# Moving the state-space parameter precompute from before the scan rounds to before the gate projections

## The chip, the cores and the metric

One Trainium2 chip, all 8 cores. Each core runs the same program on its own 1280 tokens; no data passes between cores. The metric is device time in microseconds (us) of the slowest core, for one execution of the whole layer.

## The reference, cut to what matters

One layer of a hybrid trunk, on 32 context sequences of 256 tokens and 2 latent sequences of 1024, width 2048. The parts that count here:

```python
proj = xm @ p['w_in']                      # -> u | q | k | v | g_s | g_a
# for each of 2 directions d, 64 groups, 64 complex states:
lam_bar = exp(lam * dt)                    # ssm_discretize
b_bar = ((lam_bar - 1.0) / lam)[..., None] * bmat
h = ssm_scan(ug, lam_bar, b_bar, h0, reverse=(d == 1))
y = y + real(einsum('gcp,btgp->btgc', cmat, h))
z = gelu(y); z = z * sigmoid(z @ p['w_glu'])
merged = sigmoid(g_s) * (z @ p['w_ssm_o']) + sigmoid(g_a) * (o @ p['w_attn_o'])
x = x + g1 * (merged @ p['w_out'])         # o is windowed attention over q, k, v
x = x + g2 * conv_ffn(rmsnorm(x) * (1 + sc2) + sh2)
```

What is computed from the parameters alone (`lam`, `dt`, `bmat`) depends neither on the tokens nor on the projections.

## The kernel before

The kernel is written against a small helper class `Prog`. Each operation is given to one engine (PE, ACT, DVE, POOL, or SP for transfers) with the names of what it reads and writes. Within an engine the instructions run in the order in which they are written; between engines `Prog` adds the waits that the names call for. A read waits for the last write of that name; a write waits for the last write and for all reads since. `P.barrier()` makes the next instruction of each engine wait for everything before it. Nothing else schedules the work.

Stages, in order: modulation vectors and first norm; `wqk`, `wgs`, `wga` projections (`linear_fm`), `wv` and `wu` projections; rotary and attention; the state-space part; the merge and `wout`; feed-forward up; feed-forward down; final norm. Barriers stand after the first norm, after `wu`, after attention, after the precompute and after the scan rounds.

**Projections.** `linear_fm` takes a weight matrix in blocks of 256 columns. A block is one transfer on POOL's queue (`wload`, L275), into one of three slots, and six output tiles on PE (L295, 16 matmuls each: per 128 columns two tiles of 512 tokens and one of 256). Tiles rotate through seven PSUM banks, 1 to 7; bank 0 holds the modulation sums. A tile is emptied by `epi_store`: for `wqk` a copy on DVE (L428), for the gates a sigmoid on ACT (L430), each into one of three staging buffers, from which SP stores it (L432) to `qk_T` or `sg_T` in HBM. Between gate blocks `mod_more(2)` runs two more blocks of `wmod` (L318), which use the same three slots.

**Precompute.** `ssm_pre(d)`, called for d = 0 and 1 after attention (L684 to L773 of the profile), makes from `ssmp` (lambda, log dt) and `ssmb` the tables that the rounds read: `small[d]`, 6976 numbers for each of 128 partitions. All its operations read and write one name, "sm", so that they form one chain. A pass has 20 small activations on ACT (L686, L689, L690, L708 x9, L710 x8), the rest is on DVE, mostly 128x64 numbers each. Ahead of it SP loads `ssmp`, `ssmc`, `dvec`, `bm`, `ssmb` (L239). Every DVE operation of it names `ssmp` and `ssmb` as read.

**Rounds.** 16 rounds (8 group blocks, 2 directions). `ssm_tables` on POOL (L828 on) and the first generators of `ssm_round` on DVE (L876 on) read "sm"; the transposes of u on PE (L859, L861) don't.

Of the kernel before, what the change touches and what calls it, by code (L numbers as in the profile page):

```python
# [9 lines left out]
ACT = mybir.ActivationFunctionType  # L10
# [13 lines left out]
PI = math.pi  # L24
# [159 lines left out]
def build(stop=None):  # L184
# [12 lines left out]
    act_T = scr("act_T", [DFF, NTOK], BF16)  # L197

    with ExitStack() as st:
# [78 lines left out]
        base_mark = off[0]  # L278

# [156 lines left out]
        linear_fm(xm3, "xm", "wqk", 16, 256, epi_store(qk_T, 0, None, "qk"), after_block=lambda: mod_more(1))  # L436
        linear_fm(xm3, "xm", "wgs", 16, 256, epi_store(sg_T, 0, ACT.Sigmoid, "sgs"), after_block=lambda: mod_more(2))
# [216 lines left out]
        sg_p = sgn[:, 0:1]  # L654
        sg_n = sgn[:, 1:2]
        small = {}
        for d in range(2):
            S = {}
            for nm in ("L7re", "L7im", "LCre", "LCim", "L7imS", "LCreS", "Ec8", "Es8"):
                S[nm] = alloc(512)  # L660
            S["Qc"] = alloc(5 * 64); S["Qs"] = alloc(5 * 64)
            S["Ba"] = alloc(1024); S["Bb"] = alloc(1024)
            for nm in ("rho", "pc8", "ps8"):
                S[nm] = alloc(64)
            small[d] = S
        mscr = off[0]
        ssmb = load_const("ssmb").rearrange("p (d a n) -> p d a n", d=2, a=2)
        SCR = {}
        for nm in ("dt", "th", "mg", "c", "s", "t1", "t2", "inv", "nre", "nim", "fre", "fim", "tmp"):
            SCR[nm] = alloc(64)  # L670
        SCR["Lpre"] = alloc(9 * 64); SCR["Lpim"] = alloc(9 * 64); SCR["Lnre"] = alloc(8 * 64); SCR["Lnim"] = alloc(8 * 64)
        SCR["pc"] = alloc(9 * 64); SCR["ps"] = alloc(9 * 64); SCR["rp"] = alloc(9 * 64); SCR["rn"] = alloc(8 * 64)
        tA = alloc(1024); tB = alloc(1024)
        def ssm_pre(d):
            S = small[d]
            S.update(SCR)
            kk = "sm"
            lamre = ssmp[:, d, 0, :]; lamim = ssmp[:, d, 1, :]; logdt = ssmp[:, d, 2, :]

            def dv(fn, S=S, kk=kk):  # L680
                P.op("dve", fn, reads=[kk, "ssmp", "ssmb", "sgn"], writes=[kk])

            def ac(fn, S=S, kk=kk):
                P.op("act", fn, reads=[kk, "ssmp"], writes=[kk])  # L684

            ac(lambda e, S=S, logdt=logdt: e.activation(out=S["dt"], in_=logdt, func=ACT.Exp))  # L686
            dv(lambda e, S=S, lamim=lamim: e.tensor_tensor(out=S["th"], in0=lamim, in1=S["dt"], op=ALU.mult))
            dv(lambda e, S=S, lamre=lamre: e.tensor_tensor(out=S["mg"], in0=lamre, in1=S["dt"], op=ALU.mult))
            ac(lambda e, S=S: e.activation(out=S["s"], in_=S["th"], func=ACT.Sin, scale=1.0 / 64))  # L689
            ac(lambda e, S=S: e.activation(out=S["c"], in_=S["th"], func=ACT.Sin, scale=1.0 / 64, bias=PI / 2))  # L690
            for it in range(6):
                dv(lambda e, S=S: e.tensor_tensor(out=S["t1"], in0=S["c"], in1=S["c"], op=ALU.mult))
                dv(lambda e, S=S: e.tensor_tensor(out=S["t2"], in0=S["s"], in1=S["s"], op=ALU.mult))
                dv(lambda e, S=S: e.scalar_tensor_tensor(out=S["s"], in0=S["c"], scalar=2.0, in1=S["s"], op0=ALU.mult, op1=ALU.mult))
                dv(lambda e, S=S: e.tensor_tensor(out=S["c"], in0=S["t1"], in1=S["t2"], op=ALU.subtract))
            pc = S["pc"].rearrange("p (k g) -> p k g", k=9); ps_ = S["ps"].rearrange("p (k g) -> p k g", k=9)
            rp = S["rp"].rearrange("p (k g) -> p k g", k=9); rn = S["rn"].rearrange("p (k g) -> p k g", k=8)
            dv(lambda e, pc=pc: e.memset(pc[:, 0, :], 1.0))
            dv(lambda e, ps_=ps_: e.memset(ps_[:, 0, :], 0.0))
            for k in range(1, 9):  # L700
                dv(lambda e, S=S, pc=pc, k=k: e.tensor_tensor(out=S["t1"], in0=pc[:, k - 1, :], in1=S["c"], op=ALU.mult))
                dv(lambda e, S=S, ps_=ps_, k=k: e.tensor_tensor(out=S["t2"], in0=ps_[:, k - 1, :], in1=S["s"], op=ALU.mult))
                dv(lambda e, S=S, pc=pc, k=k: e.tensor_tensor(out=S["tmp"], in0=pc[:, k - 1, :], in1=S["s"], op=ALU.mult))
                dv(lambda e, S=S, pc=pc, k=k: e.tensor_tensor(out=pc[:, k, :], in0=S["t1"], in1=S["t2"], op=ALU.subtract))
                dv(lambda e, S=S, ps_=ps_, k=k: e.tensor_tensor(out=S["t1"], in0=ps_[:, k - 1, :], in1=S["c"], op=ALU.mult))
                dv(lambda e, S=S, ps_=ps_, k=k: e.tensor_tensor(out=ps_[:, k, :], in0=S["t1"], in1=S["tmp"], op=ALU.add))
            for k in range(9):
                ac(lambda e, S=S, rp=rp, k=k: e.activation(out=rp[:, k, :], in_=S["mg"], func=ACT.Exp, scale=float(k)))  # L708
# [689 lines left out]
```

How the kernel before makes its waits and increments, by code:

```python
            def run(eng_name, eng):  # L135
                for waits, fn, (sk, inc) in self.ops[eng_name]:
                    for (wk, v) in waits:
                        eng.wait_ge(self._sem(wk), v)
                    ins = fn(eng)
                    ins.then_inc(self._sem(sk), inc)
                if eng_name == "sp":
                    for (wk, v) in final_waits:
                        eng.wait_ge(self._sem(wk), v)
```

## Time and profile before

| | |
|---|---|
| executions, us | 4390.03 and 4675.46, median 4532.75 |
| profiled execution, us | 4385.92 |
| span of its slowest core, us | 4384.4 (the eight cores: 4354.7 to 4384.4) |
| mean granted TensorE clock | 0.761 |
| busy share | PE 58%, DVE 39%, ACT 17%, POOL 13% |

The profile is that of the slowest core of one execution. "PEclk" is the granted clock as a share of 2.4 GHz: 1.00 is 2.4 GHz, 0.50 is 1.2 GHz. "Idle before" is the time in which an engine did nothing before an instruction, and behind the arrow stands what ended it. A share of busy time over the whole span is a mean over stages with different limits, so the stage table is the one to begin with. The span is cut there at the barriers and at the changes of stage: up to 224 us first norm, to 348 `wqk` and the first `wgs` block, to 784 the other gate blocks, to 931 `wv` and `wu`, to 1098 rotary, to 1426 attention, to 1615 precompute, to 2315 rounds, to 2885 merge and `wout`, to 3782 norm and up-projection, then down-projection and final norm.

### The profile page before, as it was taken

To read this page: it belongs to the slowest core of one execution; us is meant where nothing else is said; L and a number is where in the kernel's file an instruction comes from. 1 tells how busy PE (TensorE), PEld (TensorE's weight loads), DVE (VectorE), ACT (ScalarE), POOL (GpSimd) and SP (SyncE) were. 2 spreads that over 40 slices of the span, in tenths; PEclk is the share of its full clock that TensorE was granted. 3 is DMA by queue.
4 is the path that set the end of the run, shared out by engine and by line. 5 is a ranking of instruction groups with operands and counts; after the bars stand their busy time and mean duration, and the time that the engine had idled before them with its cause. 6 is when DMAs were issued, how large, how long until landed. Compare 5 with 4: busy or idle time off the path is not lost.

```text
span 4384.4 us, 45779 instructions; the slowest of 8 cores (4354.7 to 4384.4 us)
## 1 busy us (share of the span) xinstructions
PE 2539.2 (58%) x16016; PEld 1487.1 (34%) x16016; DVE 1721.9 (39%) x2400; ACT 759.7 (17%) x1362; POOL 582.3 (13%) x764
## 2 busy tenths in 40 slices
PE   1187676940444003434331877716999999599940
PEld 1143343840333002223220433303555555255520
DVE  0410000123565566677760321135777777300022
ACT  0301111100555012223220000022222222100012
POOL 0000000000000027667640230000000000000000
PEclk9698887975555555555555988857999999799975
DMA  9377666322000100000005555333333333445524
GB/s 177 77 150 156 155 150 149 75 74 81 13 19 13 48 0 7 7 7 13 7 7 98 159 144 131 102 117 69 66 62 66 58 76 76 112 110 118 113 79 134
DMA packets 144755, 358.90 MB, mean 82 GB/s; under 512 B 13680, under 2 KB 75504, under 8 KB 124656
## 3 DMA queue, kind: packets, MB, share of 16 engines
q0 software_dynamic: 24192, 170.93, 21.8%
q1 hardware_dynamic: 120336, 185.05, 13.1%
q8 instruction: 130, 2.13, 0.2%
q14 instruction: 97, 0.79, 0.1%
HBM read 450.50 MB, written 77.66 MB: 120 GB/s over the span
## 4 chain that ended last, share of the span: by engine, by line
PE 50%; DMA 18%; DVE 17%; issue 6%; ACT 5%; POOL 1%; DVEq 1%; SPq 1%; ACTq 0%; POOLq 0%
PE psbig L295 20%; PE psbig L1141 17%; DMA arena<-xT 3%; DMA arena<-qk_T 2%; DVE arena L939 2%; DMA arena<-wmod 2%; DMA arena<-x_T 2%; PE psbig L1071 2%; DMA arena<-wgs 2%; DVE arena L382 2%; ACT arena L397 1%; DVE arena L584 1%; PE psbig L1068 1%; DMA arena<-wga 1%; PE psbig L486 1%
## 5 line engine op out<-in xcount | busy, mean ns | idle before, releaser
L295 PE MATMUL psbig<-arena 128*128 128x512 bf16 (+1 forms) x5088 | 985.0, 357 | 352.7 <-DMA arena<-wglu 92.0
L295 PEld LDWEIGHTS psbig<-arena 128*128 128x128 bf16 x5088 | 502.6, 99 | 831.5 <-issue 445.5
L1141 PE MATMUL psbig<-arena 128*128 128x512 bf16 (+1 forms) x4224 | 763.7, 343 | 24.6 <-DMA arena<-wupa 24.6
L1141 PEld LDWEIGHTS psbig<-arena 128*128 128x128 bf16 x4224 | 407.9, 97 | 380.6 <-issue 27.8
L1087 DVE SCALAR_TENSOR_TENSOR arena<-psbig,arena 128x512 f32<-128x512 f32 (+1 forms) x96 | 63.6, 662 | 621.2 <-PE psbig L295 429.7
L378 PE MATMUL psbig<-arena 128*128 128x256 bf16 x240 | 52.9, 412 | 322.1 <-ACT arena L375 271.3
L1145 ACT ACTIVATE arena<-psbig,arena 128x1280 f32<-128x1280 f32 x88 | 125.1, 1421 | 600.5 <-PE psbig L1141 552.9
L375 ACT ACTIVATE arena<-arena 128x4096 bf16<-128x4096 f32 x15 | 54.1, 3608 | 966.5 <-DMA arena<-x_T 506.2
L1147 DVE SCALAR_TENSOR_TENSOR arena<-psbig,arena 128x1279 f32<-128x1279 f32 x88 | 136.4, 1551 | 185.0 <-ACT arena L1145 98.4
L462 DVE CAST arena<-arena 128x256 bf16<-128x256 f32 x10 | 3.0, 302 | 463.1 <-ACT arena L457 462.8
L621 PE MATMUL psbig<-arena 128*128 128x128 bf16 x400 | 55.3, 303 | 188.3 <-DVE arena L618 187.5
L378 PEld LDWEIGHTS psbig<-arena 128*128 128x128 bf16 x240 | 33.0, 142 | 341.1 <-issue 327.6
L946 PE MATMUL psbig<-arena 128*128 128x40 f32 x32 | 9.9, 410 | 232.5 <-POOL arena L944 232.5
L859 PE MATMUL psbig<-arena 128*128 128x128 bf16 x128 | 31.8, 248 | 191.4 <-DVE arena L773 190.9
L569 PE MATMUL psbig<-arena 128*128 128x384 bf16 x80 | 41.9, 524 | 165.6 <-issue 164.1
L1150 DVE SCALAR_TENSOR_TENSOR arena<-psbig,arena 128x1279 f32<-128x1279 f32 x88 | 135.8, 1543 | 0.0
L1155 DVE TENSOR_TENSOR arena<-arena 128x1279 f32<-128x1279 f32 x88 | 131.4, 1493 | 9.5 <-DVE arena L1153 0.5
L828 POOL COPY arena<-arena 128x64 f32<-128x64 f32 x16 | 18.5, 1156 | 872.0 <-DVE arena L773 780.4
L1153 DVE TENSOR_TENSOR arena<-arena 128x1279 f32<-128x1279 f32 x88 | 130.4, 1482 | 0.0
L966 PE MATMUL psbig<-arena 128*128 128x128 bf16 (+1 forms) x256 | 74.2, 296 | 90.3 <-DVE arena L955 90.3
L430 ACT ACTIVATE arena<-psbig 128x512 f32<-128x512 f32 (+1 forms) x96 | 50.4, 528 | 388.4 <-PE psbig L295 370.3
L970 ACT ACTIVATE arena<-psbig 128x512 bf16<-128x512 f32 x64 | 37.9, 593 | 426.8 <-PE psbig L968 425.6
(215 smaller groups left out, 3665.2 us busy)
## 6 DMA issues: line engine op xcount, KB each, us to landing
arena<-wmod POOLq DMA_DIRECT2D x48, 1024.0 KB, 17.0
arena<-wupa POOLq DMA_DIRECT2D x22, 1024.0 KB, 8.8
arena<-wupb POOLq DMA_DIRECT2D x22, 1024.0 KB, 8.9
arena<-wdown POOLq DMA_DIRECT2D x16, 1408.0 KB, 13.1
arena<-x_T SPq DMA_DIRECT2D x10, 2048.0 KB, 12.1
sg_T<-arena SPq DMA_DIRECT2D x64, 256.0 KB, 2.1
arena<-sg_T SPq DMA_DIRECT2D x64, 256.0 KB, 2.8
x_T<-arena SPq DMA_DIRECT2D x64, 256.0 KB, 2.0
```

Of the source, the lines that this page charges most:

```text
L295: P.op("pe", lambda e, ps=ps, wv=wv, k=k, mi=mi, t0=t0, n=n: e.matmul(ps[:, :n], lhsT=wv[:, k, mi * 128:(mi + 1) * 128], rhs=src_k(k)[:, t ...
L378: P.op("pe", lambda e, k=k: e.matmul(ps[:, :n], lhsT=ones_b, rhs=sq3[:, k, :], start=(k == 0), stop=(k == 15)), reads=["ones_b", ksq], wri ...
L382: P.op("dve", lambda e: e.tensor_tensor(out=xs3, in0=xs3, in1=rstd.unsqueeze(1).broadcast_to([128, 16, n]), op=ALU.mult), reads=[kx, krs], ...
L939: P.op("dve", lambda e, gl=gl: e.tensor_tensor_scan(out=vj(Vd)[:, gl, :], data0=vj(rhoM)[:, gl, :], data1=vj(Wd)[:, gl, :], initial=h0[:, ...
L966: P.op("pe", lambda e, o=o, gl=gl, c0=c0, c1=c1: e.matmul(o, lhsT=vj(Ah)[:, gl, c0:c1], rhs=v3g(PCst)[:, gl, :], start=False, stop=False), ...
L1071: P.op("pe", lambda e, k=k: e.matmul(psB[:, :n], lhsT=wAv[:, k, mi * 128:(mi + 1) * 128], rhs=osrc[:, k, t0:t0 + n], start=(k == 0), stop= ...
L1141: P.op("pe", lambda e, wv=wv, k=k, mi=mi, t0=t0, n=n, base=base: e.matmul(psbig[:, base + t0:base + t0 + n], lhsT=wv[:, k, mi * 128:(mi + ...
L1145: P.op("act", lambda e, hp=hp, acc=acc, cm=cm: e.activation(out=acc, in_=hp, func=ACT.Identity, scale=convw[:, 1, cm:cm + 1], bias=convb[: ...
L1147: P.op("dve", lambda e, hp=hp, tl=tl, cm=cm: e.scalar_tensor_tensor(out=tl[:, 1:NTOK], in0=hp[:, 0:NTOK - 1], scalar=convw[:, 0, cm:cm + 1 ...
L1150: P.op("dve", lambda e, hp=hp, tr=tr, cm=cm: e.scalar_tensor_tensor(out=tr[:, 0:NTOK - 1], in0=hp[:, 1:NTOK], scalar=convw[:, 2, cm:cm + 1 ...
L1153: P.op("dve", lambda e, acc=acc, tl=tl: e.tensor_tensor(out=acc[:, 1:NTOK], in0=acc[:, 1:NTOK], in1=tl[:, 1:NTOK], op=ALU.add), reads=["ac ...
L1155: P.op("dve", lambda e, acc=acc, tr=tr: e.tensor_tensor(out=acc[:, 0:NTOK - 1], in0=acc[:, 0:NTOK - 1], in1=tr[:, 0:NTOK - 1], op=ALU.add) ...
```

## The change

The precompute is written between the `wqk` and the `wgs` projection. Both directions use one buffer, `pers_tmp`, and after each pass SP stores it to a new scratch tensor in HBM, `sm_T[d]`. Where the precompute stood, SP loads the two tables back into SBUF, both under the name "sm". `ssmp` is loaded in both places (its initial states are read by the rounds), `ssmb` in the new place only. The barrier behind the precompute is gone. The body of `ssm_pre` is the same.

```diff
+    sm_T = scr("sm_T", [2, 128, 6976])
...
         linear_fm(xm3, "xm", "wqk", 16, 256, epi_store(qk_T, 0, None, "qk"), after_block=lambda: mod_more(1))
+        m_pre = off[0]
+        ssmp2 = load_const("ssmp").rearrange("p (d a g) -> p d a g", d=2, a=4)
+        ssmb = load_const("ssmb").rearrange("p (d a n) -> p d a n", d=2, a=2)
...
+        pers_tmp = alloc(NPERS)
+        def ssm_pre(d):
+            S = pers_views(pers_tmp)
+            S.update(SCR)
...
+        for d in range(2):
+            ssm_pre(d)
+            P.dma("sp", lambda e, d=d: e.dma_start(out=sm_T[d], in_=pers_tmp), reads=["sm"], writes=[("smT", d)])
+        off[0] = m_pre
         linear_fm(xm3, "xm", "wgs", 16, 256, epi_store(sg_T, 0, ACT.Sigmoid, "sgs"), after_block=lambda: mod_more(2))
...
         small = {}
         for d in range(2):
-            S = {}
...
-            small[d] = S
+            pbuf = alloc(NPERS)
+            P.dma("sp", lambda e, pbuf=pbuf, d=d: e.dma_start(out=pbuf, in_=sm_T[d]), reads=[("smT", d)], writes=["sm"])
+            small[d] = pers_views(pbuf)
...
-        ssmb = load_const("ssmb").rearrange("p (d a n) -> p d a n", d=2, a=2)
...
-        for d in range(2):
-            ssm_pre(d)
-        off[0] = mscr
-        P.barrier()
```

On ACT, behind the first norm (L375 to L397 before, L388 to L410 after), before:

```order
L375 ACTIVATE arena<-arena 128x4096
L380 ACTIVATE arena<-psbig 128x256
L397 ACTIVATE arena<-arena 128x256 x8
L430 ACTIVATE arena<-psbig 128x512 x2
L430 ACTIVATE arena<-psbig 128x256
```

and in the changed kernel:

```order
L410 ACTIVATE arena<-arena 128x256 x8
L472 ACTIVATE arena<-arena 128x64
L475 ACTIVATE arena<-arena 128x64
L476 ACTIVATE arena<-arena 128x64
L494 ACTIVATE arena<-arena 128x64 x9
L496 ACTIVATE arena<-arena 128x64 x8
L472 ACTIVATE arena<-arena 128x64
L475 ACTIVATE arena<-arena 128x64
L476 ACTIVATE arena<-arena 128x64
L494 ACTIVATE arena<-arena 128x64 x9
L496 ACTIVATE arena<-arena 128x64 x8
L443 ACTIVATE arena<-psbig 128x512 x2
```

The 20 activations of each pass (L472 to L496) now stand between the first norm and the first sigmoid of the gates (L430 before, L443 after).

On SP, at the end of the `wqk` stores and the start of the `sg_T` stores, with the semaphores waited for, before:

```order
L432 DMA qk_T<-arena 128x256 [waits sem_dve,dsem_sp_3]
L432 DMA sg_T<-arena 128x512 [waits dsem_sp_4,sem_act]
L432 DMA sg_T<-arena 128x512 [waits sem_act,dsem_sp_5]
L432 DMA sg_T<-arena 128x256 [waits sem_act,dsem_sp_6]
L432 DMA sg_T<-arena 128x512 [waits sem_act,dsem_sp_7]
```

and in the changed kernel:

```order
L445 DMA qk_T<-arena 128x256 [waits sem_dve,dsem_sp_3]
L240 DMA arena<-ssmp 128x512 [waits dsem_sp_4]
L240 DMA arena<-ssmb 128x4096 [waits dsem_sp_5]
L564 DMA sm_T<-arena 128x6976 [waits dsem_sp_6,sem_dve]
L564 DMA sm_T<-arena 128x6976 [waits dsem_sp_7,sem_dve]
L445 DMA sg_T<-arena 128x512 [waits dsem_sp_0,sem_act]
L445 DMA sg_T<-arena 128x512 [waits sem_act,dsem_sp_1]
```

Two loads and two stores now stand between the last store of `qk_T` and the first of `sg_T`; each of the two stores waits for DVE.

On SP behind the last attention store, in the changed kernel (before, `ssmb` stood in place of the two `sm_T` rows):

```order
L240 DMA arena<-ssmc 128x4096
L240 DMA arena<-dvec 128x64
L240 DMA arena<-bm 128x160
L786 DMA arena<-sm_T 128x6976
L786 DMA arena<-sm_T 128x6976 [waits dsem_sp_6]
```

The second load of `sm_T` waits for the first one's semaphore.

## Rows read from the trace of the kernel before

**Rows 1.** Stage table: window, its length, busy us (instructions) by engine, clock, DMA.

```profile
core 1: us, PE busy (x) PEld busy (x) DVE busy (x) ACT busy (x) POOL busy (x), PEclk, DMA share, GB/s
...
348.00:784.00 436.00, 314.79 (x2346) 170.42 (x2343) 0.00 (x0) 48.99 (x93) 22.81 (x44) 0.83 0.67 151
...
1426.00:1615.00 189.00, 0.00 (x0) 0.00 (x0) 110.56 (x398) 15.46 (x44) 0.00 (x0) 0.50 0.07 28
```

**Rows 2.** Timeline of PE around the first gate blocks: start, length, instruction, idle before.

```profile
291.31 17.47 PE L295 MATMUL psbig<-arena 128*128 128x512 bf16 x96 [0.57 <-DMA arena<-wqk]
...
328.81 19.21 PE L295 MATMUL psbig<-arena 128*128 128x256 bf16 x112 [3.32 <-DVE arena L428]
347.87 1.75 PE L318 MATMUL psbig<-arena 128*128 128x2 bf16 x64
359.88 19.67 PE L295 MATMUL psbig<-arena 128*128 128x512 bf16 x96 [10.27 <-DMA arena<-wgs]
```

**Rows 3.** Timeline of ACT through the precompute of both directions.

```profile
1529.34 0.26 ACT L686 ACTIVATE arena<-arena 128x64 f32<-128x64 f32 x1 [51.58 <-DVE arena L773]
...
1556.76 1.28 ACT L708 ACT_TABLE_LOAD   x1 [24.52 <-DVE arena L706]
1558.06 3.06 ACT L708 ACTIVATE arena<-arena 128x64 f32<-128x64 f32 x9
1561.21 2.71 ACT L710 ACTIVATE arena<-arena 128x64 f32<-128x64 f32 x8
```

**Rows 4.** Timeline of DVE and POOL: first and last of 398 instructions, first of the rounds.

```profile
1443.54 0.23 DVE L687 TENSOR_TENSOR arena<-arena 128x64 f32<-128x64 f32 x1 [19.36 <-DMA arena<-ssmb]
...
1615.00 0.23 DVE L773 TENSOR_TENSOR arena<-arena 128x64 f32<-128x64 f32 x1
1615.40 1.23 DVE L876 TENSOR_TENSOR arena<-arena 128x1024 f32<-128x1024 f32 x1 [0.17 <-DVE arena L773]
...
1615.56 1.16 POOL L828 COPY arena<-arena 128x64 f32<-128x64 f32 x1 [780.40 <-DVE arena L773]
```

**Rows 5.** SP's issues before the precompute, then the same transfers: KB, us to landing.

```profile
1428.72 0.34 SPq L239 DMA_DIRECT2D arena<-ssmp  x1
1429.11 0.42 SPq L239 DMA_DIRECT2D arena<-ssmc  x1
...
1430.51 1.00 SPq L239 DMA_DIRECT2D arena<-ssmb  x1
...
arena<-ssmc SPq DMA_DIRECT2D x1, 2048.0 KB, 8.5
arena<-ssmb SPq DMA_DIRECT2D x1, 2048.0 KB, 12.4
...
arena<-bm SPq DMA_DIRECT2D x1, 80.0 KB, 8.0
arena<-dvec SPq DMA_DIRECT2D x1, 32.0 KB, 8.3
```

**Rows 6.** DMA issues of the whole span: count, KB each, median us to landing.

```profile
sg_T<-arena SPq DMA_DIRECT2D x64, 256.0 KB, 2.1
...
arena<-xT SPq DMA_DIRECT2D x5, 2048.0 KB, 11.4
yT<-arena SPq DMA_DIRECT2D x5, 2048.0 KB, 8.7
...
o_T<-arena SPq DMA_DIRECT2D x8, 640.0 KB, 2.9
...
arena<-act_T SPq DMA_DIRECT2D x16, 320.0 KB, 17.5
sg_T<-arena SPq DMA_DIRECT2D x32, 128.0 KB, 1.9
...
kTo<-qk_T SPq DMA_DIRECT2D x1, 1280.0 KB, 15.0
```

**Rows 7.** Timeline of SP, DVE and ACT where the gate blocks begin.

```profile
343.19 0.79 SPq L432 DMA_DIRECT2D qk_T<-arena  x2
...
342.36 1.02 DVE L428 COPY arena<-psbig 128x512 f32<-128x512 f32 x2 [6.64 <-DMA qk_T<-arena]
...
343.77 1.28 ACT L430 ACT_TABLE_LOAD   x1 [122.25 <-PE psbig L295]
...
348.15 0.60 ACT L430 ACTIVATE arena<-psbig 128x512 f32<-128x512 f32 x1 [1.72 <-PE psbig L318]
348.63 0.53 POOL L275 DMA_DIRECT2D arena<-wgs  x1 [16.78 <-PE psbig L318]
```

**Rows 8.** Windows around the first `wgs` waits, columns as in the stage table.

```profile
343.00:348.00 5.00, 5.00 (x38) 3.03 (x36) 3.43 (x3) 2.65 (x4) 0.00 (x0) 1.00 0.49 183
...
353.00:358.00 5.00, 0.00 (x0) 0.00 (x0) 0.00 (x0) 0.00 (x0) 0.00 (x0) 0.50 0.98 158
...
359.00:365.00 6.00, 5.12 (x14) 1.90 (x15) 0.00 (x0) 0.00 (x0) 0.00 (x0) 0.55 1.03 160
365.00:373.00 8.00, 8.00 (x47) 4.35 (x45) 0.00 (x0) 1.58 (x3) 0.00 (x0) 1.00 0.97 236
```

More of the change, by code:

```diff
@@ L278, in build, with pers_views @@
         base_mark = off[0]
+        sg_p = sgn[:, 0:1]
+        sg_n = sgn[:, 1:2]
+        PERS = [("L7re", 512), ("L7im", 512), ("LCre", 512), ("LCim", 512), ("L7imS", 512), ("LCreS", 512), ("Ec8", 512), ("Es8", 512),
+                ("Qc", 320), ("Qs", 320), ("Ba", 1024), ("Bb", 1024), ("rho", 64), ("pc8", 64), ("ps8", 64)]
+        NPERS = sum(n for _, n in PERS)
+        def pers_views(buf):
+            out, o = {}, 0
+            for nm, n in PERS:
+                out[nm] = buf[:, o:o + n]
+                o += n
+            return out
         def linear_fm(src, src_key, wname, Kc, NB, epi, after_block=None, src_k=None):
@@ L436, in build @@
         linear_fm(xm3, "xm", "wqk", 16, 256, epi_store(qk_T, 0, None, "qk"), after_block=lambda: mod_more(1))
+        m_pre = off[0]
+        ssmp2 = load_const("ssmp").rearrange("p (d a g) -> p d a g", d=2, a=4)
+        ssmb = load_const("ssmb").rearrange("p (d a n) -> p d a n", d=2, a=2)
+        SCR = {}
+        for nm in ("dt", "th", "mg", "c", "s", "t1", "t2", "inv", "nre", "nim", "fre", "fim", "tmp"):
+            SCR[nm] = alloc(64)
+        SCR["Lpre"] = alloc(9 * 64); SCR["Lpim"] = alloc(9 * 64); SCR["Lnre"] = alloc(8 * 64); SCR["Lnim"] = alloc(8 * 64)
@@ L653, in build @@
         hfin4 = hfin.rearrange("p (d g q) -> p d g q", d=2, g=64)
-        sg_p = sgn[:, 0:1]
-        sg_n = sgn[:, 1:2]
         small = {}
         for d in range(2):
-            S = {}
[L659 to L664, printed above, removed]
-            small[d] = S
@@ L666, in build @@
-        mscr = off[0]
-        ssmb = load_const("ssmb").rearrange("p (d a n) -> p d a n", d=2, a=2)
[L668 to L673, printed above, removed]
```

191 lines of the change are left out of this document (95 added, 96 removed).

## The prediction

> **What bounds the kernel now.** I read the table by stage first [rows 1], then the pieces of it that the change touches. No single engine is the bound: the kernel is a row of stages that wait for each other at barriers. In 348 to 784 us (gate projections) PE is busy 315 of 436 us, and what it waits for is weights: after each block of 96 matmuls it idles about 10 us until the next `wgs` block lands [rows 2]. DVE and POOL do almost nothing there, and this is the room that the change wants to use. In 1426 to 1615 us the opposite holds: PE is busy 0.0 us, POOL 0.0 us, DVE runs 398 small instructions. This is `ssm_pre`, fully exposed. It divides [rows 3 to 5]: constants are requested from 1428.72, the first DVE instruction runs at 1443.54, the pass of direction 0 lasts until 1529.34 (85.8 us), that of direction 1 until the first instruction of the scan rounds at 1615.40 (86.1 us). Inside a pass the work is one chain, DVE to ACT to DVE: the ACT powers of direction 1 end at 1563.92, 34.6 us after its start, behind 24.5 us of waiting for DVE.
>
> **What the change removes.** The 172 us of passes leave this place. What stays is loading. From rows 5: `ssmc`, `dvec`, `bm`, `ssmb` (4208 KB) were issued from 1429.11 and the last landed at 1430.51 + 12.38 = 1442.9, 13.8 us; with about 2 us fixed (128 KB land in 1.9 us, rows 6) that is 4208 / 11.8 = 357 KB/us. A table buffer is 128 x 6976 x 4 bytes = 3488 KB, so 2 + 9.8 = 11.8, say 12 us alone. `ssmb` is not loaded here any more; the first table load queues behind 2160 KB: 1429.1 + 2 + 5648 / 357 = 1446.9. Both loads write the key "sm", so the second waits for the first: 1446.9 + 11.8 + 0.2 = 1458.9 for the first round's DVE and POOL work instead of 1615.4. The rounds need both directions' key, so nothing starts earlier but the small transposes of u. **Saved: 156.5 us.** Bounds: the fastest store row gives (640 - 256) KB / (2.9 - 2.1) us = 480 KB/us, a transfer of 8.9 us and a saving of 163.8; the slow row of `xT`, 11.4 us for 2048 KB, gives 31.4 + 19.4 us and a saving of 135.3 [rows 6].
>
> **What it adds, on the path.** The order of the queues decides, not the busy shares. On ACT, all 40 small activations of both passes now stand ahead of the first sigmoid that empties a gate bank. On SP, both stores to `sm_T` stand ahead of the first `sg_T` store. On PE nothing moves. So:
> - Seven banks rotate. At 343 us the last `wqk` copies leave DVE [rows 7], and the six tiles of the first `wgs` block fit in banks that those copies free, as before. The seventh tile (first of block two, PE start 359.88 [rows 2]) fits as well. The eighth needs a sigmoid.
> - DVE can start when `ssmp` and `ssmb` are in. SP is through its last `qk_T` store at 343.19 + 0.79 = 344.0 [rows 7]. Alone, 2304 KB would take 2 + 6.5 us: 353. But from 348.6 three weight loads keep the DMA engines 0.97 or more busy until 373, and only 0.49 of them are taken before [rows 7, 8]. The row of a large transfer in that neighbourhood is `kTo`, 1280 KB in 15.0 us [rows 6], which scaled gives 27 us: 371. I take 357, near the low end, since 4 us pass before the crowd.
> - Direction 0: 357 + 85.8 = 442.8. Direction 1 overwrites the same buffer, so it waits for the store: + 12 = 454.8. Direction 1: + 86.1 = 540.9.
> - Sigmoids can begin when the ACT powers of direction 1 end, at 454.8 + 34.6 = 489.4. Three staging buffers take three of them, PE does three more tiles, and stops again: the fourth sigmoid needs the first `sg_T` store, which SP issues only after the second `sm_T` store, and that one waits for the end of direction 1. It then lies behind 3488 KB in the same queue. The rows show what this does: `dvec`, 32 KB, landed after 8.3 us, behind `ssmc` with 8.5 [rows 5]. So 540.9 + 12 + 0.7 (one sigmoid, 0.60 [rows 7], and its release) = 553.6.
> - PE thus starts the fifth tile of block two at 553.6. Before, it did so 0.3 of a block before its end: 359.88 + 19.67 - 0.3 x 17.47 = 374.3. The late start is 179.3 us. After the idle time PE runs at 1.2 GHz: the block that began cold took 19.67 us, one that began warm 17.47 [rows 2], and the granted clock stood at 0.55 and then at 1.00 [rows 8]. Once more that is 2.2 us. **Added: 181.5 us.**
>
> Nothing prefetched in the stall shortens what follows: the three weight slots hold the running block and two `wmod` blocks, so the next `wgs` load is issued at the block's end as always. Later stages are the same instructions, shifted.
>
> Bounds of the added part. Low: start at 353, transfers of 8.9 us, and an `sg_T` store that overtakes (2.1 us): 353 + 85.8 + 8.9 + 86.1 + 2.1 + 0.7 = 536.6, so 164.5 us. High: start at 371, stores like `yT` (8.7 us for 2048 KB, so 14.8): 573.2, so 201.1 us.
>
> **Sum.** 4385.9 us is the profiled execution (span 4384.4 and 1.5 around it). 4385.9 - 156.5 + 181.5 = 4410.9, say 4411. With all low bounds 4385.9 + 0.7 = 4387, with all high ones 4385.9 + 65.8 = 4452. The two timed executions shown, 4390.03 and 4675.46, have their median at 4532.75; the sum belongs beside the lower one, which the profile is like.
>
> **Arbitration, from the notes.** No row shows how a large SP load shares the engines with POOL's weight loads. The Trainium skill (DMA: Bandwidth & Descriptors, Queues, rings and completion order) says that each DMA engine takes turns between queues, a packet at a time, so the load would run at about half rate in the crowd and not behind it; this speaks for 357 rather than for a start after 373, which would put 16 us on the sum.
>
> **Rivals.**
> - *Real overlap*: the passes vanish behind the gate matmuls, 4385.9 - 156.5 = 4229. For it speaks DVE's idle time of 436 us; against it that sigmoids and passes share ACT in program order. The Trainium skill (Perfetto Trace Analysis, Optimization Strategy) says that where regimes have different busiest engines, interleaving them may improve performance; by that rule this would be the outcome. It would need the passes to be interleaved with the gate tiles, and here they stand ahead of them. Chance 0.03.
> - *ACT is the only block*: were the `sg_T` stores not held up by SP, the sigmoids would drain from 489.4 (with a table load 1.3 and 0.6: 491.3) and PE would resume the eighth tile there instead of at about 365.5, 128 us late with the cold clock. 4385.9 - 156.5 + 128 = 4357. Against it: the store order on SP and only three staging buffers. Chance 0.06.
> - *Slow transfers, over 2% slower*: four transfers of 3488 KB lie one after another on the path, two each way, with all eight cores moving them at once. Each us more per transfer costs 4 us. Over 2% (88 us) is reached at 12 + (88 - 25) / 4 = 28 us each, 125 KB/us. For it speaks `act_T`, 320 KB in 17.5 us in a crowd [rows 6]; against it every large row without a crowd, the worst being 180 KB/us. It would give 4480 or so. Chance 0.06.
>
> **How the numbers follow.** The forecast has 0.85. About 2% is what a measurement of this kernel can tell from no change. Faster by over 2% (below 4298) is only the real overlap: 0.03. Slower (above 4474) is the slow transfer: 0.06. Same: 0.91. The range leaves out the three rivals (0.15) and almost nothing of the forecast: 4387 to 4452.
>
> **What would show it.** In the changed profile: PE idle from about 366 to 490 and again from about 502 to 553, the second gap ended by ACT L443 or its store; ACT's sigmoids in a group of three, then a gap until the second `sm_T` store has landed; the passes at 86 us each in 357 to 541; table loads of about 16 and 12 us between the last `o_T` store and the first POOL table instruction, some 30 us after it. Wrong would be: sigmoids running between the two passes, an `sg_T` store ahead of the second `sm_T` store, a transfer above 20 us, or a later stage whose length changes by more than 10 us.

## The result and the profile after

The change makes the kernel slightly slower. Median of the kernel after: 4419.64 us (eleven executions, 4414.19 to 4529.34); of the kernel before, on the same chip: 4393.51 us (ten executions, 4382.11 to 4675.46). The ratio is 1.0071, 95% interval 1.0059 to 1.0082, so some 31 us more (26 to 36). The upper ends of these spreads are executions in which one die ran at a lower clock; the ratios leave them out.

| us | before | after |
|---|---|---|
| median | 4393.51 | 4419.64 |
| span of the slowest core in the profiled execution | 4384.4 | 4426.0 |
| first instruction of the rotary stage, mean of 8 cores | 932.0 | 1118.8 (+186.8) |
| first table instruction of the scan rounds on POOL | 1608.7 | 1643.2 (+34.5) |
| first matmul of the up-projection | 2993.2 | 3027.6 (+34.5) |

Two steps add up to the difference: 186.8 us are lost up to the end of the projections, 152.3 us (186.8 - 34.5) are won back behind attention, and from there on all is shifted, by the same 34.5 us. By core the loss is between 168.3 and 200.9 us.

The head of the page, for the slowest core of the profiled execution:

```profile
span 4426.0 us, 45785 instructions; the slowest of 8 cores (4393.7 to 4426.0 us)
...
PE 2538.7 (57%) x16016; PEld 1489.0 (34%) x16016; DVE 1720.3 (39%) x2400; ACT 758.8 (17%) x1363; POOL 584.4 (13%) x764
...
L308 PE MATMUL psbig<-arena 128*128 128x512 bf16 (+1 forms) x5088 | 988.4, 357 | 549.9 <-ACT arena L443 174.4
```

The busy shares are those of before to a point, and would not show the change. The last row does: of the 549.9 us in which PE was idle ahead of a projection matmul, 174.4 us were ended by the sigmoids of L443. The table by stage says where. From here on rows are of core 1, the core that the rows of before are from, and this view has the columns of [rows 1]:

```profile
348.00:973.00 625.00, 318.03 (x2272) 169.19 (x2273) 113.84 (x399) 66.25 (x139) 21.09 (x40) 0.73 0.52 118
973.00:1119.00 146.00, 142.38 (x1187) 129.09 (x1184) 18.23 (x46) 15.94 (x43) 1.58 (x3) 1.00 0.21 45
1615.00:1651.00 36.00, 2.88 (x16) 1.60 (x16) 0.00 (x0) 2.03 (x5) 0.00 (x0) 0.50 0.77 285
```

The gate blocks took 436 us with 315 us of PE [rows 1]; they now take 625 us with 318 us of PE. DVE's 114 us stand in the stage, as the change wants it, but most of them not beside PE's work: PE waits through them. Behind attention 36 us are left of 189 us, filled with transfers (285 GB/s). The timeline of PE shows the wait in one view, to be set beside [rows 2]:

```profile
358.00 5.09 PE L308 MATMUL psbig<-arena 128*128 128x512 bf16 x16 [13.55 <-DMA arena<-wgs]
490.31 10.70 PE L308 MATMUL psbig<-arena 128*128 128x512 bf16 x48 [127.22 <-ACT arena L443]
553.88 7.87 PE L308 MATMUL psbig<-arena 128*128 128x512 bf16 x32 [52.88 <-ACT arena L443]
```

One tile of block two (16 matmuls), 127 us of nothing, three tiles, 53 us of nothing, two tiles: a block that took 19.67 us [rows 2] takes 203.8 us. ACT, in the same stretch, shows what each of the two waits was for:

```profile
382.84 1.28 ACT L494 ACT_TABLE_LOAD   x1 [24.75 <-DVE arena L492]
...
453.18 0.26 ACT L472 ACTIVATE arena<-arena 128x64 f32<-128x64 f32 x1 [63.19 <-DMA sm_T<-arena]
...
485.54 2.71 ACT L496 ACTIVATE arena<-arena 128x64 f32<-128x64 f32 x8
488.27 1.28 ACT L443 ACT_TABLE_LOAD   x1
489.56 1.36 ACT L443 ACTIVATE arena<-psbig 128x512 f32<-128x512 f32 x3
553.14 1.36 ACT L443 ACTIVATE arena<-psbig 128x512 f32<-128x512 f32 x3 [62.21 <-DMA sg_T<-arena]
```

Read it downwards. The second pass starts when the first `sm_T` store has landed (63.19 us of idle time ended by it). Its last powers are L496; the first three sigmoids follow within 2 us, behind a table load. The fourth waits 62.21 us for the `sg_T` store that frees its staging buffer. Why that store is so late stands on SP's queue:

```profile
339.24 0.39 SPq L240 DMA_DIRECT2D arena<-ssmp  x1
339.73 0.39 SPq L240 DMA_DIRECT2D arena<-ssmb  x1
442.03 98.56 SPq L564 DMA_DIRECT2D sm_T<-arena  x2
540.74 17.96 SPq L445 DMA_DIRECT2D sg_T<-arena  x9
```

SP stands for 98.56 us at the two table stores: the second waits for the end of the second pass. The first `sg_T` store is issued at 540.74. The length of the transfers is read from the chain of work that ended last (start, us):

```profile
339.73 15.73 DMA arena<-ssmb
...
442.03 11.00 DMA sm_T<-arena
```

### The profile page after: what moved, and what is told of

It reads as the page before. It is cut to its first block, busy times and chain, and to the rows that moved or that the text cites. A ratio compares the mean times of both kernels' runs of the same rounds, so it can differ in the third digit from the quotient of the medians.

```text
span 4426.0 us, 45785 instructions; the slowest of 8 cores (4393.7 to 4426.0 us)
## 1 busy us (share of the span) xinstructions
PE 2538.7 (57%) x16016; PEld 1489.0 (34%) x16016; DVE 1720.3 (39%) x2400; ACT 758.8 (17%) x1363; POOL 584.4 (13%) x764
## 4 chain that ended last, share of the span: by engine, by line
PE 49%; DMA 20%; DVE 17%; issue 6%; ACT 5%; POOL 2%; DVEq 1%; SPq 1%; ACTq 0%; POOLq 0%
PE psbig L308 19%; PE psbig L1150 17%; DMA arena<-xT 3%; DMA arena<-qk_T 2%; DMA arena<-x_T 2%; DVE arena L948 2%; DMA arena<-wmod 2%; DMA arena<-wga 2%; PE psbig L1080 2%; DMA arena<-wgs 2%; DVE arena L395 2%; ACT arena L410 1%; DVE arena L713 1%; PE psbig L1077 1%; PE psbig L608 1%
## 5 line engine op out<-in xcount | busy, mean ns | idle before, releaser
L308 PE MATMUL psbig<-arena 128*128 128x512 bf16 (+1 forms) x5088 | 988.4, 357 | 549.9 <-ACT arena L443 174.4
L388 ACT ACTIVATE arena<-arena 128x4096 bf16<-128x4096 f32 x15 | 54.1, 3608 | 964.7 <-issue 899.4
L750 PE MATMUL psbig<-arena 128*128 128x128 bf16 x400 | 55.3, 303 | 189.0 <-DVE arena L747 188.3
L443 ACT ACTIVATE arena<-psbig 128x512 f32<-128x512 f32 (+1 forms) x96 | 50.1, 526 | 444.6 <-PE psbig L308 364.0
L394 DVE RECIPROCAL arena<-arena 128x256 f32<-128x256 f32 x15 | 26.3, 1754 | 220.3 <-ACT arena L393 220.3
```

The lines of the kernel that those rows point to most:

```text
L308: P.op("pe", lambda e, ps=ps, wv=wv, k=k, mi=mi, t0=t0, n=n: e.matmul(ps[:, :n], lhsT=wv[:, k, mi * 128:(mi + 1) * 128], rhs=src_k(k)[:, t ...
```

## Experiments

Every run is compared with the kernel before on the same chip; a ratio stands with its 95% interval. "Start of rotary" and "start of rounds" are means over the eight cores of the profiled execution, as in the first table (before 932.0 and 1608.7, after 1118.8 and 1643.2).

### Each of the two blocks alone

The prediction says that two things hold PE: ACT's program order (127 us) and SP's store order (53 us more). Four kernels take them apart.

**e1** takes the second `sm_T` store out from ahead of the `sg_T` stores and leaves ACT alone:

```diff
         for d in range(2):
             ssm_pre(d)
-            P.dma("sp", ... out=sm_T[d], in_=pers_tmp ...)
+            if d == 0:
+                P.dma("sp", ... out=sm_T[d], in_=pers_tmp ...)
         linear_fm(... "wgs" ...)
+        P.dma("sp", ... out=sm_T[1], in_=pers_tmp ...)
         linear_fm(... "wga" ...)
```

> Only the second sm_T store moves: SP issues it behind the last sg_T store of the wgs projection. My theory: in the changed kernel PE stands still twice in block two, first until ACT is through with the powers of direction 1 (eighth gate tile at 490.3 us on core 1), then until the second sm_T store lets the sg_T stores through (fifth tile of the block at 553.9). Without the second hold the fifth tile starts when the three before it are done, 490.3 + 10.7 = 501.0, that is 52.9 us earlier: 4419.6 - 52.9 = 4367 us. Rival: ACT's order alone sets the end of the stall and SP's order costs nothing: 4420. Rival: the transfer is what costs, wherever it stands: 4367 + 11 = 4378.

Measured: 4376.77 us, ratio 0.9961 (0.9913 to 1.0008), a wide interval (4355 to 4397 us on the base of 4393.5) that the profile narrows: start of rotary 1056.8, 62.0 us ahead of the kernel after, and start of rounds 1580.2, 28.5 us ahead of the kernel before. PE:

```profile
357.04 6.34 PE L308 MATMUL psbig<-arena 128*128 128x512 bf16 x16 [13.12 <-DMA arena<-wgs]
487.44 16.40 PE L308 MATMUL psbig<-arena 128*128 128x512 bf16 x80 [124.06 <-ACT arena L443]
```

The first wait stands as it was and the second is gone: once the sigmoids may run, five tiles pass in a row. Each sigmoid's buffer was free because its store had not been queued behind DVE. The times alone don't part the expectation (4367) from the rival at 4378: the interval holds both, and of the ten executions three, the profiled one among them, took 4355 us and four 4376 to 4377. Why there are two groups isn't known. What the rival says of the transfer can be read in the trace. Where the moved store now stands, behind the last `wgs` block, PE's first wait for `wga` weights is 9.2 to 11.6 us on the eight cores, against 7.6 to 9.7 before: 2.3 us more in the mean, not 11.

**e2** does the reverse. The 40 small activations of the precompute are replaced by 40 DVE instructions that write a constant, so that ACT has nothing of it; its tables hold no valid values.

```diff
+            class _A:
+                ...
+                def activation(self, out, in_, **kw):
+                    return self.e.tensor_scalar(out=out, in0=in_, scalar1=0.0, scalar2=0.5, ...)
             def ac(fn, S=S, kk=kk):
-                P.op("act", fn, reads=[kk, "ssmp"], writes=[kk])
+                P.op("dve", lambda e, fn=fn: fn(_A(e)), reads=[kk, "ssmp"], writes=[kk])
```

> The 40 activations of the precompute are replaced by DVE instructions of the same size that write a constant (the tables, and so the state-space output, are other numbers); ACT has nothing but sigmoids in this stretch. The SP order is as in the changed kernel. My theory: SP's order is enough to hold PE. Each pass becomes shorter by about 3 us (9.8 us of ACT turns into 20 x 0.33 us on DVE), the fifth tile starts some 6 us earlier: 4413 us. Rival: ACT's order is the cause of the stall, and without it the passes are hidden: about 4240.

Measured: 4408.51 us, ratio 1.0064 (1.0041 to 1.0086). First PE, then ACT, then SP:

```profile
361.18 14.33 PE L308 MATMUL psbig<-arena 128*128 128x512 bf16 x64 [13.86 <-DMA arena<-wgs]
543.61 6.67 PE L308 MATMUL psbig<-arena 128*128 128x512 bf16 x32 [168.11 <-ACT arena L443]
```

```profile
343.51 1.36 ACT L443 ACTIVATE arena<-psbig 128x512 f32<-128x512 f32 x3
542.87 0.60 ACT L443 ACTIVATE arena<-psbig 128x512 f32<-128x512 f32 x1 [197.99 <-DMA sg_T<-arena]
```

```profile
438.85 93.81 SPq L570 DMA_DIRECT2D sm_T<-arena  x2
532.81 20.64 SPq L445 DMA_DIRECT2D sg_T<-arena  x12
```

ACT is free and does three sigmoids in a row, from 343.51, and then waits 198 us for a staging buffer. PE gets three tiles further (64 matmuls instead of 16) and stops until the same point in time. The row of PE names ACT; the cause is SP. Taking ACT's 40 instructions away brings only 16 us at the start of rotary, because the second block ends last, and the ratio can't be told from that of the kernel after (1.0059 to 1.0082). The rival of about 4240 us is refuted.

**e3** takes both away: no activations on ACT (the edit of e2, tables without valid values), and both `sm_T` stores behind the `wgs` projection. **e3b** has the activations and both stores late; its table of direction 0 is overwritten by that of direction 1 before it is stored.

```diff
         for d in range(2):
             ssm_pre(d)
-            P.dma("sp", ... out=sm_T[d], in_=pers_tmp ...)
         linear_fm(... "wgs" ...)
+        for d in range(2):
+            P.dma("sp", ... out=sm_T[d], in_=pers_tmp ...)
         linear_fm(... "wga" ...)
```

> As the kernel without the 40 activations, and both sm_T stores stand behind the wgs projection (both then store the buffer as pass 1 leaves it). My theory: with both holds gone the passes lie beside gate tiles. Before, less what the changed kernel saves behind attention (mean of the eight cores 152.3 us): 4393.5 - 152.3 = 4241 us, plus up to 5 for the two loads. The rival for which the passes on DVE disturb the gate stage itself (or the stall comes from the ssmb load): above 4300.

> The changed kernel with both sm_T stores behind the wgs projection (both then store the buffer as pass 1 leaves it, so the tables of direction 0 are other numbers); the activations stay on ACT. My theory: what is left is ACT's order alone, and direction 1 no longer waits for the first store (10.9 us): 4367 - 11 = 4356 us. If the stall were the SP order's alone, this would be as low as 4241.

Measured: e3 4242.07 us, ratio 0.9687 (0.9665 to 0.9709), start of rotary 942.5 and of rounds 1464.9; e3b 4359.08 us, ratio 0.9957 (0.9939 to 0.9975), start of rotary 1059.1. The first PE group with an idle time behind the first `wgs` block, in e3b:

```profile
479.29 16.81 PE L308 MATMUL psbig<-arena 128*128 128x512 bf16 x80 [112.92 <-ACT arena L443]
```

e3 has no such row. With e1 to e3b the two blocks form a square, start of rotary:

| | `sm_T` stores ahead | second or both stores late |
|---|---|---|
| ACT work ahead | 1118.8 | 1056.8 (e1), 1059.1 (e3b) |
| no ACT work | 1102.8 (e2) | 942.5 (e3) |

Alone, removing the SP block gives 60 us and removing the ACT block 16; together they give 176. The two blocks don't add: either alone holds PE. That DVE is busy with the precompute costs PE next to nothing: in e3 DVE runs all of both passes during the gates, and the start of rotary is 10.5 us behind the kernel before. Where those 10.5 us are, the waits of PE in the gate stage of e3 show (core 1; us in total, times, longest):

```profile
PE psbig L308 <- DMA arena<-wga: 66.4, 7, 18.4
```

In the kernel before none of these seven was longer than 9.0 us on this core. The 18.4 us come where the two `sm_T` stores are issued, behind the last `wgs` block. On the eight cores PE waits there for 17.3 to 18.4 us (on four of them in two parts, for `wmod` and then `wga`), 9.3 us more in the mean than before, so this one wait is most of the 10.5 us. In e3b it is of the same size, and in e1, with one store there, 2.3 us more than before. This would account for e3b being no better than e1, although its second pass doesn't wait for the first store.

### The same instructions, spread

**e4** computes everything. The instructions of `ssm_pre` are put in a list, and behind the epilogue of each gate tile `pre_step` writes the next six, with groups of ACT instructions kept together; each store goes into the list where its pass ends, with five tiles' pause for the buffer behind the first.

```diff
+        def with_pre(epi):
+            def f(*a):
+                epi(*a)
+                pre_step()
+            return f
...
             def dv(fn, S=S, kk=kk):
-                P.op("dve", fn, reads=[kk, "ssmp", "ssmb", "sgn"], writes=[kk])
+                pre_q.append((False, lambda fn=fn: P.op("dve", fn, reads=[kk, "ssmp", "ssmb", "sgn"], writes=[kk])))
...
-        linear_fm(... "wgs", 16, 256, epi_store(sg_T, 0, ...), ...)
+        linear_fm(... "wgs", 16, 256, with_pre(epi_store(sg_T, 0, ...)), ...)
```

> The changed kernel with the same instructions of the precompute, but written in portions of six behind each gate tile (from the first wgs tile on), the stores with them, instead of all ahead of the first. Everything is computed. My theory: it was the order on ACT and SP that held PE, not the work, so the passes now lie beside the gate blocks: 4393.5 - 152.3 (what the changed kernel saves behind attention) = 4241, plus up to 6 for the ssmb load and ACT table loads between sigmoids: 4243 us. Rival: the chain between DVE and ACT stops sigmoids often enough to cost a third of the passes again: 4300 or more.

Measured: 4244.01 us against 4377.4, ratio 0.9701 (0.9687 to 0.9716). This is the real overlap that the first rival spoke of. The Trainium skill (Perfetto Trace Analysis, Optimization Strategy) says that interleaving regimes whose most contended engines differ may improve performance; the traces of this kernel agree. The stage table of core 1 shows it, same columns:

```profile
348.00:800.00 452.00, 324.34 (x2376) 178.65 (x2377) 114.71 (x402) 72.21 (x146) 21.66 (x41) 0.82 0.75 168
```

DVE's 114.71 us and ACT's 72.21 us lie in a stage of 452 us, where the kernel after needs 625 for the same numbers. Start of rotary 948.1, start of rounds 1471.5. So 16.1 us of loss remain at the start of rotary. Most of them are two waits. PE of core 0 in the `wga` blocks, and SP:

```profile
657.30 18.79 PE L308 MATMUL psbig<-arena 128*128 128x512 bf16 x96 [8.36 <-DMA arena<-wga]
...
694.33 19.05 PE L308 MATMUL psbig<-arena 128*128 128x512 bf16 x96 [16.65 <-DMA arena<-wga]
```

```profile
677.28 0.95 SPq L583 DMA_DIRECT2D sm_T<-arena  x1
```

The store of 3488 KB is issued just as PE ends a block and the next weights are requested; the wait for them doubles. The first store, issued at 497.76, stands likewise ahead of a wait of 15.47 us. Over the cores it is 12.7 to 16.1 us at the first store and 13.0 to 17.8 at the second, where the waits next to them have 7.4 to 9.9. Against the wait just before, that is 5.5 and 8.5 us more in the mean, 14.0 of the 16.1. The rival of 4300 us or more is refuted.

**e7 and e8** move these stores to where no weights are waited for. e7 (on top of e5, below) issues the second one between `wv` and `wu`, a stage in which PE is busy 142.38 of 146 us (the row 973 to 1119 above). e8 also cuts the first one into four pieces of 872 KB, each behind the fourth of a block's six tiles.

e7:

```diff
         for d in range(2):
             ssm_pre(d)
-            pre_q.append((False, lambda d=d: P.dma("sp", ... out=sm_T[d], in_=pers_tmp ...)))
             if d == 0:
+                pre_q.append((False, lambda d=d: P.dma("sp", ... out=sm_T[d], in_=pers_tmp ...)))
                 pre_q.extend([None] * 5)
...
+        P.dma("sp", ... out=sm_T[1], in_=pers_tmp, reads=["sm"], writes=[("smT", 1)])
         for b in range(4):
             mod_more(1)
             wb, wkey = wload(din["wu"][b] ...)
```

e8, in the function that writes the next instructions of the list (`tile` is the number of the tile in its block, from 0):

```diff
+            if pre_q and isinstance(pre_q[0], int):
+                if tile == 3 or tile is None:
+                    cc = pre_q.pop(0)
+                    c0 = cc * (NPERS // 4)
+                    c1 = c0 + NPERS // 4
+                    P.dma("sp", ... out=sm_T[0][:, c0:c1], in_=pers_tmp[:, c0:c1], reads=["sm"], writes=[("smTc", cc)])
+                    ...
+                return
```

> As the interleaved kernel with early read-back; the second table store is issued behind the wv projection, where the DMA engines are 0.2 busy, and no longer among the wga blocks. In the interleaved kernel one wait for a weight block around 690 us is 16 to 18 us on most cores where its neighbours are 8 to 9, just where this store runs. My theory: the store takes the engines from the weight load, so without it that wait goes to 8.5 and the kernel gains 8 to 9 us: 4211 - 8.5 = 4202 us, ratio 0.960. Rival: the long wait comes from the DVE work beside it: it stays.

> In addition the first table store is cut into four pieces of 872 KB, one issued behind the fourth tile of each of four gate blocks, when the weight loads of the block have landed (the DMA engines stand at 0.22 from 373 to 380 us in the profile of the kernel before); direction 1 begins behind the fourth. My theory: the wait around 510 us (13 to 16 us) falls to 8 to 10 as well, another 5 to 6 us: 4197 us, ratio 0.9585.

Measured: e7 4206.52 us, ratio 0.9578 (0.9535 to 0.9621), start of rotary 940.7; e8 4200.83 us, ratio 0.9564 (0.952 to 0.9607), start of rotary 935.9, 3.9 us behind the kernel before. The intervals of the two ratios overlap with each other and with that of e5 on the same chip (0.9591, below), so the times don't show the gain of either step; the waits do. The block around 690 us in e7, and the block around 510 us in e7 and in e8, all of core 0:

```profile
683.81 19.42 PE L308 MATMUL psbig<-arena 128*128 128x512 bf16 x94 [8.74 <-DMA arena<-wga]
```

```profile
518.77 20.02 PE L308 MATMUL psbig<-arena 128*128 128x512 bf16 x94 [14.90 <-DMA arena<-wgs]
```

```profile
513.31 18.36 PE L308 MATMUL psbig<-arena 128*128 128x512 bf16 x94 [8.92 <-DMA arena<-wgs]
```

16.65 us became 8.74 without the second store there (7.3 to 8.7 us over the cores), and the DVE work beside it is still there, so the rival falls. 14.90 became 8.92, and this wait lies ahead of the first piece: in e8 nothing is stored there any more. What the pieces cost is read behind them, SP and PE of core 0:

```profile
527.86 0.33 SPq L469 DMA_DIRECT2D sm_T<-arena  x1
```

```profile
542.75 36.30 PE L308 MATMUL psbig<-arena 128*128 128x512 bf16 x188 [9.50 <-DMA arena<-wgs]
```

A piece lands in 3.7 to 5.1 us, about when its block ends. The three waits next behind pieces (the second piece has none behind it) are 7.8 to 10.0 us over the cores, and together 1.3 us longer in the mean than the same three in e7. So moving and cutting the store removes a long wait and costs about a microsecond, if that.

### The loads behind attention

The kernel after keeps 32.3 us there. **e6** gives the two loads two names, so that the second doesn't wait for the first and POOL's first table needs only the first.

```diff
-            P.dma("sp", ... out=pbuf, in_=sm_T[d] ..., writes=["sm"])
+            P.dma("sp", ... out=pbuf, in_=sm_T[d] ..., writes=["sm%d" % d])
...
-            kk = "sm"
+            kk = "sm%d" % d
```

> The changed kernel, only that the two loads of tables behind attention write two names, sm0 and sm1, in place of one. The first round then waits for the first table alone, and the second load is issued without waiting for the first. My theory: the rounds start one transfer earlier, 12 us (the profile of the changed kernel: 14 us): 4419.6 - 12 = 4408 us, ratio to before 1.0035. Rival: POOL's second set of tables then waits for the second load, so nothing is gained: 4420.

Measured: 4390.27 us against 4377.4, ratio 1.0032 (1.0019 to 1.0045). From start of rotary to start of rounds 508.6 us instead of 524.4, 15.8 less. The interval lies wholly below that of the kernel after (1.0059 to 1.0082), so the rival, for which nothing is gained, is refuted. In the kernel after SP and POOL read:

```profile
1618.84 0.34 SPq L240 DMA_DIRECT2D arena<-ssmp  x1
...
1620.63 18.80 SPq L786 DMA_DIRECT2D arena<-sm_T  x2
```

```profile
1651.15 1.26 POOL L837 COPY arena<-arena 128x64 f32<-128x64 f32 x1 [627.52 <-DMA arena<-sm_T]
```

and in e6, where `ssmp` is issued at 1585.41:

```profile
1587.21 1.74 SPq L786 DMA_DIRECT2D arena<-sm_T  x2
```

```profile
1603.35 1.17 POOL L837 COPY arena<-arena 128x64 f32<-128x64 f32 x1 [612.69 <-DMA arena<-sm_T]
```

18.80 us for two issues means that SP stood at the second; 1.74 us that it did not. POOL begins 17.9 us behind `ssmp`'s issue instead of 32.3. e6 has the same gate blocks as the kernel after, yet its start of rotary is 1105.7 instead of 1118.8: two profiled executions of the same instructions differ there by 13 us. 6.9 us of it already stand where block two of the gates begins (352.5 instead of 359.4, mean of the cores). This measures how far a single profile can be trusted for that term.

**e5** is e4 with the two names and with the load of direction 0 issued ahead of attention, into the idle weight slots.

```diff
+        pre0 = arena[:, wbuf_off:wbuf_off + NPERS]
+        P.dma("sp", ... out=pre0, in_=sm_T[0], reads=[("smT", 0)], writes=["sm0"])
         NSET = 3        # attention begins here
```

> As the interleaved kernel, and the table of direction 0 is read back during attention, into the weight slots that stand empty there, under a name of its own; that of direction 1 keeps its place behind attention, also with its own name. My theory: the first round is paced by POOL's tables (some 30 us from the first table instruction to the first DVE work that needs them), and these need the table of direction 0 alone. They start when attention ends, about 28 us earlier: 4243 - 28 = 4215 us. Rival: the generators on DVE need ssmc anyway, which lands about 9 us after attention, and the rounds are bound by DVE: only 20 us, 4223. Rival: the table load disturbs attention: 4243.

> The interleaved kernel with the early read-back once more, as the measure for the two beside it: ratio to before 0.962, as it was.

Measured: e5 4227.43 us, ratio 0.962 (0.9601 to 0.9639), where e4 had 0.9701 beside the same kernel before, so some 35 us less (start of rounds in the profiles: 28.3 less). On the base of 4377.4 the interval is 4203 to 4219 us, which holds the 4215 that were expected and neither rival; the same kernel on another chip, e5b, 4213.76 us against 4401.74, ratio 0.9591 (0.9546 to 0.9636). From start of rotary to start of rounds 490.8 us, 32.6 less than e4's 523.4: the 32.3 us of loading are gone whole. POOL no longer waits for a transfer:

```profile
1466.05 0.24 POOL L864 COPY arena<-arena 128x64 f32<-128x64 f32 x1 [601.17 <-PE psbig L897]
```

The best kernel, e8, holds e4, e5, e7 and the cut store. Its ratio is 0.9564, so it is 4.4% faster than the kernel before, and 5% than the change as it was made (0.9564 / 1.0071).

## Why the prediction was right or wrong

**The base: this step failed.** The sum, "4385.9 - 156.5 + 181.5 = 4410.9", starts from the profiled execution, 4385.9 us. The median shown of before was 4532.75 us, of two executions that lay 285 us apart. Beside that median a forecast of 4411 reads as 2.7% faster, while the text forecast 25 us more than before. Ten executions put the kernel before at 4393.51 us, so the base was 8 us low against the median of ten and 147 us below the median that was shown. The text said that the sum belonged beside the lower execution, and was right in that. 4393.5 + 25.0 = 4418.5 would have met the measured 4419.64 by 1 us, but that is partly luck: the ratio gives 31 us (26 to 36), and the forecast of 25.0 lies just below. The mechanism and the verdict (no change beyond 2%, ratio 1.0071) came as forecast, and so did the direction against the profiled execution.

**Saved behind attention, 156.5 us: measured 152.3.** From `ssmp`'s issue to POOL's first table instruction, core 1 took 1615.56 - 1428.72 = 186.8 us before and takes 1651.15 - 1618.84 = 32.3 us now, so 154.5 on this core, where 30.2 us were forecast to remain. The two loads in the chain of the kernel after (start, us):

```profile
1620.63 18.41 DMA arena<-sm_T
1639.11 11.54 DMA arena<-sm_T
```

The second took 11.54 us, as estimated (12). The first, behind `ssmc`, landed 20.2 us after `ssmp`'s issue where 18.2 were forecast, and this is the shortfall on this core. That the one name for both loads costs 15.8 us is what e6 shows.

**Added in the gate stage, 181.5 us: measured 186.8, by core 168.3 to 200.9.** The steps on core 1, forecast and measured:

| step | forecast | measured |
|---|---|---|
| DVE starts the first pass | 357 | 355.55 |
| first `sm_T` store issued | 442.8 | 442.03 |
| second pass starts | 454.8 | 453.18 |
| sigmoids begin | 489.4 | 489.56 |
| second pass ends | 540.9 | 540.2 |
| fourth sigmoid | 552.9 | 553.14 |
| fifth tile of block two on PE | 553.6 | 553.88 |
| its delay against before | 179.3 | 179.6 |

The chain up to the fifth tile holds to 2 us at each step. The first step is partly luck: `ssmb` was issued at 339.73, where the forecast let the loads begin at 344.0, and took 15.73 us, where 13 were given to both; the two errors offset each other. Core 1 starts the rotary stage 189.0 us later, so 9.4 us come after that point, where 2.2 were forecast. The cold clock takes its part as forecast: the two last tiles of the block take 7.87 us, where two warm ones took a third of 17.47 us [rows 2], 5.8; the granted clock stood at its lower level, 1.2 GHz, behind the 53 us of idle time and then rose:

```profile
554.00:558.00 4.00, 4.00 (x10) 1.37 (x9) 0.00 (x0) 1.90 (x5) 0.00 (x0) 0.50 0.44 164
558.00:562.00 4.00, 4.00 (x40) 2.67 (x39) 0.00 (x0) 1.37 (x4) 0.00 (x0) 0.88 0.64 230
```

What had no term in the sum is longer waits for weights ("later stages are the same instructions, shifted"). First before, then after, the waits of PE of core 1 from there to the rotary stage (us in total, times, longest):

```profile
PE psbig L295 <- DMA arena<-wga: 58.4, 7, 9.0
PE psbig L295 <- DMA arena<-wgs: 52.6, 6, 9.4
```

```profile
PE psbig L308 <- DMA arena<-wgs: 58.6, 6, 10.6
PE psbig L308 <- DMA arena<-wga: 58.2, 7, 8.5
```

Six `wgs` waits are 6.0 us longer in all. The `wga` waits are equal. In the mean of the cores the six are 50.6 us before and 55.5 after, but 50.3, 51.9 and 51.8 in e1, e2 and e6, which have the precompute in the same place. So they are no steady cost of the change; what made them long in this one profile isn't known. The whole term moved by 13 us between two profiles of the same instructions there (186.8 and 173.7 us), and 181.5 lies between them.

The times give a second measure, an estimate: the timed 31 us and the 152.3 us won back make 183 us added, and for e6, 14 us by its ratio and 168.1 us won back make 182. Both are near the 181.5 of the forecast. By this, of the 6 us between the timed 31 and the forecast 25.0, the larger part (156.5 - 152.3 = 4.2 us) is in what is saved behind attention, which was set too high, and the mechanism of the added part stands.

**Arbitration.** `ssmb` landed 15.73 us after its issue and DVE began at 355.55, so it was not held until 373. In the trace of core 1 the `wgs` load is issued at 343.46 on POOL's queue while `ssmb` is under way, and both take longer than before: `ssmb` 15.73 us instead of 12.4 [rows 5], `wgs` 14.40 instead of 11.12. The Trainium skill (DMA: Bandwidth & Descriptors, Queues, rings and completion order) says that an engine takes turns between queues; the trace agrees as far as the two shared the engines. But `ssmb` was issued ahead of the weight loads, so no run here shows what a load issued behind them would have met. The fourth sigmoid also shows the order within SP's queue: 553.14 - 540.74 = 12.4 us behind the issue of a store that lands in 2.1 us [rows 6], since 3488 KB stood ahead of it.

**The rivals.** *Real overlap* didn't happen, for the reason given (program order on ACT, and on SP). It was priced at 4229, and a kernel that interleaves the passes reaches it nearly: e4 brought 4244 and, with the stores out of the way of the weights and one table loaded ahead of time, e8 4201. *ACT as the only block* is refuted: e2 has no ACT block and loses nearly as much. Its price, 4357, is that of a kernel without the SP block, and e1, which is that kernel, came out between 4355 and 4397; e3b, with both stores late, took 4359.08. *Slow transfers* is refuted: in the kernel after, over the eight cores, the stores took 9.7 to 11.6 us and the loads 11.0 to 19.0, below the 28 us at which it would have decided. What e4 shows is that transfers of this size do cost, but in another place, a weight wait beside them.

## What to carry to other kernels

Moving a chain of small operations "under" a matmul stage hides nothing when the chain stands ahead of the stage's own work on an in-order queue; follow every queue that the moved block touches, the stores on SP too, and ask which of the stage's own instructions is the first behind it. Two such blocks hide each other: at the start of rotary, removing one of them shows 62 us (e1) or 16 us (e2) of 176, so they have to be taken away together (e3) before the idea is judged. Written in small portions behind each tile, the same instructions cost 16 us in place of 187 (e4), and most of what remains is in the large transfers, which belong where nothing waits for weights.

## What the runs showed of the hardware

- A store of 3488 KB issued beside a weight load of 1 MB lengthened PE's wait for the weights from between 7.4 and 9.9 us to between 12.7 and 17.8 us (e4). In pieces of 872 KB, issued behind the fourth tile of a block, it left the next waits at 7.8 to 10.0 us (e8), 0.4 us each above those of e7. With no weight load beside it, it landed in 9.7 to 11.6 us (kernel after).
- A wait that a row puts down to ACT (168.11 us of PE in e2) can belong to a queue further back: ACT waited for a staging buffer, the buffer for a store, the store for an earlier instruction in SP's queue that waited for DVE. ACT's own row (197.99 us) and SP's issue of 93.81 us show it.
- Two profiled executions of the same gate instructions (the kernel after and e6) differed by 13 us in the mean over eight cores at the end of the stage, 6.9 us of it from before block two, while the timed ratios have intervals of 0.1 to 0.5% to either side. A difference of less than some 10 us up to that point is not to be read from one profile against another; that the six `wgs` waits of the kernel after were long by 5 us is such a case.
